# Turning x tiles and attention values by DMA within SBUF instead of on TensorE

### What does this kernel compute?

```python
h = rms_norm(x, pre_norm_g)                    # over 1024 features
proj = h @ w_in                                # 1024 -> 2816
a_u, a_v, sq, sk, sv, mq, z = split(proj)      # 512 512 256 128 128 256 1024
y_a = chunked_spatial_gating(gelu(a_u), gelu(a_v), ...)   # per 128-token chunk: u * (tril(w_s) @ norm(v) + b_s)
y_b = sliding_window_attention(sq, sk, sv, sinks, rel_bias)   # window 128, 4 q heads / 2 kv heads x 64
mk, mv = split(rms_norm(mem, mem_norm_g) @ w_mem_kv)
y_c = memory_cross_attention(mq, mk, mv)       # 4 heads x 64, 256 memory tokens
y = concat(y_a, y_b, y_c) * silu(z)            # 512 + 256 + 256
x = x + rms_norm(y @ w_out, post_norm_g)
```

### What does the change do?

The x tiles from the seventh on (`T_DMA = 6`) are turned by one DMA within SBUF from `xs` into `hT`, issued by the sync engine; the first six tiles and the memory tiles stay on TensorE. As no engine evicts such a tile, the gain of the norm is multiplied in before, along the free axis, by an instruction that reads a copy of the gain on all partitions (`gpreb`, a new load). The attention values are turned by one DMA from `ybc` into a new tile `ycT`, and their product with silu(z) moves from VectorE to the end of GpSimd's step. The buffer that GpSimd's DMAs use for descriptors is set to 8192 bytes. Waits on the old transposes become waits on the DMAs or on GpSimd's product; the spatial product no longer waits for an eviction of x, except once at the start.

```diff
--- before.py
+++ after.py
@@ -24,6 +24,7 @@
 G_V = (4, 6, 11, 12)
 G_U = (8, 9, 10, 13)
 G_Z = (18, 19, 20, 21, 14, 15, 16, 17)
+T_DMA = 6
 PIECES = [(512, 1152), (2176, 2688), (2688, 2816), (0, 512), (1664, 2176), (1152, 1664)]
@@ -50,7 +51,7 @@
 def build_program():
-    nc = bass.Bass("TRN2", target_bir_lowering=False)
+    nc = bass.Bass("TRN2", target_bir_lowering=False, dynamic_dma_scratch_size=8192)
     def din(name, shape):
         return nc.dram_tensor(name, list(shape), F32, kind="ExternalInput").ap()
@@ -176,6 +183,11 @@
     def xa_tile(n):
         return tO if n == 3 else xa[n % 3]
+    def tr_count(n):
+        return 16 * ((n - T_DMA) // 2 + 1)
     def sync(q):
@@ -221,11 +234,25 @@
                 q.dma_start(out=out_d[n * P:(n + 1) * P, :], in_=xd[n % 2][:]).then_inc(d_out[n % 2], 16)
             n = step + 1
             if 0 <= n < NT:
+                q.wait_ge(v_pvs, n + 1)
+                q.wait_ge(v_pvm, n + 1)
+                if n >= 2:
+                    q.wait_ge(g_yc, n - 1)
+                q.dma_start(out=ycT[n % 2][:], in_=ybc[n % 2][:], transpose=True).then_inc(d_ycT[n % 2], 16)
                 if n >= 2:
                     q.wait_ge(d_out[n % 2], 16 * (n // 2))
                 else:
                     q.wait_ge(v_bias, 1)
                 q.dma_start(out=xd[n % 2][:], in_=x_d[n * P:(n + 1) * P, :]).then_inc(d_xd[n % 2], 16)
+            n = step + 8
+            if n < NT:
+                s, t = divmod(n, 4)
+                q.wait_ge(v_xs, seq_x(n) + 1)
+                if s >= 2 and t == 0:
+                    q.wait_ge(p_pj, (s - 1) * GPS)
+                q.dma_start(out=hT[s % 2][:, :, t * P:(t + 1) * P], in_=xs[n % 2][:], transpose=True).then_inc(d_tr[n % 2], 16)
         for i in range(2):
             q.wait_ge(d_out[i], 16 * (NT // 2))
@@ -272,7 +299,10 @@
         def project(s, j):
             if j == 0:
-                q.wait_ge(v_hT, seq_x(4 * s + 3) + 1)
+                q.wait_ge(v_hT, seq_x(min(4 * s + 3, T_DMA - 1)) + 1)
+                if s:
+                    for i in range(2):
+                        q.wait_ge(d_tr[i], tr_count(4 * s + 2 + i))
             if s == 0 and j in (0, 4, 7, 8, 14, 18):
                 q.wait_ge(d_win[(0, 4, 7, 8, 14, 18).index(j)], 16)
             if j in G_V:
@@ -345,8 +375,8 @@
         def spatial(n):
             q.wait_ge(v_vhat, n + 1)
-            q.wait_ge(v_hT, seq_x(min(n + 6, NT - 1)) + 1)
             if n == 0:
+                q.wait_ge(v_hT, seq_x(4) + 1)
                 q.wait_ge(v_wsT, 1)
             else:
                 q.wait_ge(v_pvm, n)
@@ -362,7 +392,7 @@
             vcur = Vaug[s % 3][:, t, :, :]
             q.wait_ge(v_E, 2 * n + 2)
             if n:
-                q.wait_ge(v_ctr, n)
+                q.wait_ge(v_pvs, n)
             else:
                 q.wait_ge(v_hT, seq_x(5) + 1)
             q.wait_ge(a_pj, s * GPS + G_SV + 1)
@@ -386,18 +416,10 @@
                                  rhs=mvaug[s // 4][:, mb, h, 0:65], start=(mb == 0), stop=(mb == 1))
             r.then_inc(p_pvm, 1)
-        def y_transposes(n):
-            q.wait_ge(v_pvs, n + 1)
-            q.wait_ge(v_pvm, n + 1)
-            v = bk[B_S1][:, 0:256].bitcast(BF16).rearrange("p (k c) -> p k c", k=4)
-            for c in range(4):
-                r = q.transpose(out=v[:, c, :], in_=ybc[n % 2][:, c * P:(c + 1) * P], identity=ident_bf[:])
-            r.then_inc(p_ctr, 1)
         def out_project(n, half):
             if half == 0:
                 q.wait_ge(g_ya, n + 1)
-                q.wait_ge(v_ctr, n + 1)
+                q.wait_ge(g_yc, n + 1)
             if n == 0:
                 q.wait_ge(d_wout[half], 16)
@@ -466,17 +488,10 @@
                 project(s, j + 3)
                 if part == 0:
                     mem_logits(s, 0)
-            if has_n:
-                y_transposes(n)
             if has_b:
                 project(s, j + 4)
             if step >= 0:
                 out_project(step, 1)
-            if step + 8 < NT:
-                q.wait_ge(v_hT, seq_x(step + 8))
-                if has_n:
-                    q.wait_ge(v_pvm, n + 1)
-                transposes(seq_x(step + 8), B_S0)
             if has_b and part in (0, 3):
                 project(s, j + 5)
@@ -485,7 +500,10 @@
         def square(ja, tile):
             if ja >= 2:
-                q.wait_ge(p_tr, ja - 1)
+                if ja - 2 >= seq_x(T_DMA):
+                    q.wait_ge(d_tr[ja % 2], tr_count(ja - 6))
+                else:
+                    q.wait_ge(p_tr, ja - 1)
                 q.wait_ge(g_ra, ja - 1)
             q.activation(out=xs[ja % 2][:], in_=tile[:], func=AF.Square, accum_out=ssA[ja % 2][:]).then_inc(a_sq, 1)
@@ -635,6 +653,14 @@
             q.tensor_scalar(out=xs[ja % 2][:], in0=tile[:], scalar1=rrA[ja % 2][:, 0:1], scalar2=None,
                             op0=ALU.mult).then_inc(v_xs, 1)
+        def normalise_x(n):
+            if n == T_DMA:
+                q.wait_ge(d_gpreb, 16)
+            q.wait_ge(g_rr, seq_x(n) + 1)
+            q.scalar_tensor_tensor(out=xs[n % 2][:], in0=xa[n % 3][:], scalar=rrA[n % 2][:, 0:1], in1=gpreb[:],
+                                   op0=ALU.mult, op1=ALU.mult).then_inc(v_xs, 1)
         def hT_out(ja, bank, gam, dst, col):
             q.wait_ge(p_tr, ja + 1)
             v = bk[bank][:].bitcast(BF16).rearrange("p (k c) -> p k c", k=8)
@@ -725,7 +749,7 @@
             q.reciprocal(out=rden[i][:], in_=den[i][:]).then_inc(v_rden, 1)
             q.wait_ge(v_rden, n + 1)
             if n >= 2:
-                q.wait_ge(p_ctr, n - 1)
+                q.wait_ge(d_ycT[n % 2], 16 * (n // 2))
             q.tensor_tensor(out=ybc[i][:, 0:256].rearrange("p (h d) -> p h d", h=4), in0=o[:, :, 0:64],
                             in1=rden[i][:].unsqueeze(2).to_broadcast([P, 4, 64]), op=ALU.mult).then_inc(v_pvs, 1)
@@ -737,16 +761,6 @@
             q.wait_ge(v_rdm, n + 1)
             q.tensor_tensor(out=ybc[i][:, 256:512].rearrange("p (h d) -> p h d", h=4), in0=o[:, :, 0:64],
                             in1=rdm[i][:].unsqueeze(2).to_broadcast([P, 4, 64]), op=ALU.mult).then_inc(v_pvm, 1)
-        def y_out(n):
-            s, t = divmod(n, 4)
-            q.wait_ge(p_ctr, n + 1)
-            q.wait_ge(a_pj, s * GPS + G_Z[7] + 1)
-            if n >= 3:
-                q.wait_ge(p_out, 2 * (n - 2))
-            v = bk[B_S1][:, 0:256].bitcast(BF16).rearrange("p (k c) -> p k c", k=4)
-            q.tensor_tensor(out=yT[n % 3][:, 4:8, :], in0=v, in1=sz47[s % 2][:, :, t * P:(t + 1) * P],
-                            op=ALU.mult).then_inc(v_ctr, 1)
         def out_scale(n, half):
             hs = slice(half * 512, (half + 1) * 512)
@@ -825,7 +839,7 @@
             if step >= 0:
                 out_scale(step, 0)
             if step + 8 < NT:
-                normalise(seq_x(step + 8), xa_tile(step + 8))
+                normalise_x(step + 8)
             if has_b and part == 1:
                 vhat_out(4 * s)
                 stats(4 * s + 1)
@@ -840,12 +854,8 @@
                 vhat_out(4 * s + 2)
             elif has_b and part == 3:
                 gate_z(s, 1)
-            if has_n:
-                y_out(n)
             if step >= 0:
                 out_scale(step, 1)
-            if step + 8 < NT:
-                hT_x(step + 8, B_S0)
             if has_b and part == 2:
                 vhat_out(4 * s + 3)
             elif has_b and part == 3:
@@ -888,6 +898,15 @@
                 q.wait_ge(p_out, 2 * (n - 2))
             q.tensor_tensor(out=yT[n % 3][:, 0:4, :], in0=tA[n % 2][:].rearrange("p (g c) -> p g c", g=4),
                             in1=gu[s % 2][:, :, t * P:(t + 1) * P], op=ALU.mult).then_inc(g_ya, 1)
+        def y_out(n):
+            s, t = divmod(n, 4)
+            q.wait_ge(d_ycT[n % 2], 16 * (n // 2 + 1))
+            q.wait_ge(a_pj, s * GPS + G_Z[7] + 1)
+            if n >= 3:
+                q.wait_ge(p_out, 2 * (n - 2))
+            q.tensor_tensor(out=yT[n % 3][:, 4:8, :], in0=ycT[n % 2][:], in1=sz47[s % 2][:, :, t * P:(t + 1) * P],
+                            op=ALU.mult).then_inc(g_yc, 1)
         def out_rms(n):
             r, ss = r2[n % 2], ss2[n % 2]
@@ -946,6 +965,8 @@
                 out_rms(step)
             if has_n and part == 3:
                 gate(n)
+            if has_n:
+                y_out(n)
     with nc.Block() as block:
         @block.tensor
```

More of the change, by code:

```diff
@@ L64, in build_program @@
     gmem_d = din("gmem", [P, 8])
+    gpreb_d = din("gpreb", [P, D])
     gpost_d = din("gpost", [P, D])
@@ L91, in build_program @@
     gmem = sb("gmem", [P, 8])
+    gpreb = sb("gpreb", [P, D])
     gpost = sb("gpost", [P, D])
@@ L124, in build_program @@
     ybc = ring("ybc", [P, 512], BF16, 2)
+    ycT = ring("ycT", [P, 4, P], BF16, 2)
     yT = ring("yT", [P, 8, P], BF16, 3)
@@ L147, in build_program @@
     d_x3 = sem("d_x3")
+    d_tr = [sem(f"d_tr{i}") for i in range(2)]
```

(18 more changed lines are left out.)

### Where does the old version spend its time?

How to read it: one execution, slowest core, us unless ns; L and a number is a source line. 1 busy time by engine, 2 the same in 40 slices (tenths; PEclk the granted TensorE clock), 3 DMA queues, 4 the chain that set the end, 5 groups by cost and what they waited for, 6 DMA issues and landing times.

```text
span 632.4 us, 12227 instructions; the slowest of 8 cores (628.0 to 632.4 us)
## 1 busy us (share of the span) xinstructions
PE 533.3 (84%) x3428; PEld 262.4 (41%) x3428; DVE 369.1 (58%) x1010; ACT 338.9 (54%) x580; POOL 166.9 (26%) x284
## 2 busy tenths in 40 slices
PE   0646597998999899998999899989998999997564
PEld 0315343453445444453445344534453444543221
DVE  0514515557765767566766586577657664785532
ACT  2323326664665575675657575757665765574110
POOL 5303102223231341232232223232313321333110
PEclk9987869998999999998999899999999999998866
DMA  8999972021222122223222213212322112122221
GB/s 188 219 254 201 196 128 68 34 79 57 95 106 101 68 101 101 101 101 102 100 101 101 85 58 134 100 61 101 102 100 85 52 66 68 67 99 73 75 89 67
DMA packets 25556, 64.58 MB, mean 102 GB/s; under 512 B 3473, under 2 KB 11793, under 8 KB 25490
## 3 DMA queue, kind: packets, MB, share of 16 engines
q1 hardware_dynamic: 16130, 54.88, 25.2%
q0 software_dynamic: 9360, 8.91, 10.2%
HBM read 55.92 MB, written 16.78 MB: 115 GB/s over the span
## 4 chain that ended last, share of the span: by engine, by line
PE 62%; DVE 12%; issue 8%; DMA 7%; ACT 6%; POOL 3%; DVEq 1%; ACTq 0%; POOLq 0%
PE bk L252 26%; PE bk L409 15%; PE bk L259 8%; DMA sb_wmem_bf<-wmem 7%; DVE sb_hT L641 3%; DVE sb_tO L759 2%; PE bk L268 2%; DVE sb_vhat L685 2%; POOL sb_rs L881 2%; PE bk L342 2%; ACT L514 1%; PE bk L354 1%; ACT sb_junk L580 1%; PE bk L239 1%; DVE sb_xs L635 1%
## 5 line engine op out<-in xcount | busy, mean ns | idle before, releaser
L252 PE MATMUL bk<-sb_hT,sb_win_bf 128*128 128x512 bf16 x1088 | 257.5, 381 | 6.4 <-ACT sb_sztmp L525 3.4
L252 PEld LDWEIGHTS bk<-sb_hT,sb_win_bf 128*128 128x128 bf16 x1088 | 99.2, 98 | 110.4 <-issue 12.7
L409 PE MATMUL bk<-sb_wout_bf,sb_yT 128*128 128x512 bf16 x512 | 132.5, 406 | 10.0 <-DVE sb_tO L759 6.8
L759 DVE TENSOR_TENSOR sb_tO<-bk,sb_gpost 128x512 f32<-128x512 f32 x64 | 44.0, 687 | 71.9 <-ACT sb_junk L580 71.7
L409 PEld LDWEIGHTS bk<-sb_wout_bf,sb_yT 128*128 128x128 bf16 x512 | 50.1, 102 | 78.4 <-issue 30.0
L580 ACT ACTIVATE sb_junk<-bk 128x512 bf16<-128x512 f32 x64 | 38.2, 598 | 66.2 <-PE bk L409 66.1
L259 PE MATMUL bk<-sb_win_bf,sb_hT 128*128 128x512 bf16 x256 | 67.8, 413 | 1.2 <-DMA sb_win_bf<-win 1.2
L889 POOL TENSOR_TENSOR sb_yT<-sb_tA,sb_gu 128x512 bf16<-128x512 f32 x32 | 51.2, 1599 | 57.8 <-DVE sb_tA L704 45.3
L490 ACT ACTIVATE sb_xs<-sb_xa 128x1024 bf16<-128x1024 f32 x35 | 37.0, 1056 | 25.5 <-DMA sb_xa<-mem 14.0
L869 POOL TENSOR_SCALAR sb_rrA<-sb_ssA 128x1 f32<-128x1 f32 x36 | 6.9, 192 | 160.4 <-ACT sb_xs L490 158.9
L714 DVE TENSOR_TENSOR sb_E<-sb_E,sb_EBT 128x512 bf16<-128x512 f32 (+1 forms) x64 | 45.8, 756 | 0.2 <-ACT sb_E L558 0.2
(11 more groups left out here) (84 smaller groups left out, 650.5 us busy)
## 6 DMA issues: line engine op xcount, KB each, us to landing
sb_xd<-x SPq DMA_DIRECT2D x32, 512.0 KB, 4.3
out<-sb_xd SPq DMA_DIRECT2D x32, 512.0 KB, 2.6
sb_xa<-x SPq DMA_DIRECT2D x31, 512.0 KB, 5.5
sb_win_bf<-win POOLq DMA_DIRECT2D x4, 1024.0 KB, 55.3
sb_xa<-mem SPq DMA_DIRECT2D x4, 512.0 KB, 14.9
sb_wout_bf<-wout POOLq DMA_DIRECT2D x2, 1024.0 KB, 38.6
sb_win_bf<-win POOLq DMA_DIRECT2D x1, 1280.0 KB, 20.0
sb_wmem_bf<-wmem POOLq DMA_DIRECT2D x1, 1024.0 KB, 46.1
```

Of the source, the lines that this page charges most:

```text
L252: r = q.matmul(out=o[:], lhsT=win_bf[:, k, col:col + P], rhs=hT[s % 2][:, k, :], start=(k == 0), stop=(k == 7))
L409: r = q.matmul(out=bk[B_D][:], lhsT=yT[n % 3][:, k, :], rhs=wout_bf[:, k, half * 512:(half + 1) * 512], start=(k == 0), stop=(k == 7))
L759: q.tensor_tensor(out=tO[:, hs], in0=bk[B_D][:], in1=gpost[:, hs], op=ALU.mult).then_inc(v_o, 1)
```

### How fast was the old version?

| what | before |
|---|---|
| time, median of 3 (lowest, highest) | 633.59 us (633.45, 635.3) |
| the profiled execution: its own time | 633.93 us |
| the profiled execution: span of its slowest core | 632.4 us |
| TensorE matmul busy over the span | 533.3 us (84%) |
| VectorE, ScalarE, GpSimd busy over the span | 369.1, 338.9, 166.9 us |
| 300 to 420 us: TensorE, VectorE, ScalarE, GpSimd busy of 120 us | 112.39, 79.11, 74.99, 34.11 us |
| 300 to 420 us: granted TensorE clock, DMA share, GB/s | 0.99, 0.27, 93 |

### What was predicted before the run?

The prediction took TensorE to bound the kernel where the change acts, busy 112.39 of 120 us. From 633.6 us it subtracted 53 for removed transposes and wait and added 27 for new waits: 607.6, predicted as 608 us, between 586 and 642.

### What happened to the run time?

Change in run time: -4.5%.

The changed kernel takes 606.0 us (605.12 to 606.76, 4 runs) against 634.44 us in the same runs (633.45 to 636.35): ratio 0.9548, 95% interval 0.9518 to 0.9578, 28.4 us faster.

What follows compares the result with a forecast made beforehand.

Steps and rivals of the forecast that it cites:

- GpSimd's product: Values' product on GpSimd, behind the output's norm and every fourth step the gate: delays the output product, 10 us.
- The wait of the spatial product: In TensorE's stream, the spatial product's wait on the eviction of the turned x tile goes: about 25 us in all.
- TensorE's removed work: Transposes leaving TensorE's stream: 0.61 us per step for x, 0.39 for y; 28 us for 26 x and 32 y tiles.
- Late x tiles: Before the projection in every fourth step, x's DMA queues behind a residual load: 2.5 us stall in seven groups, 17 us.
- The strongest way to the other side: If a turning DMA lands 12 us after issue, x comes 8.5 us late in seven groups: 651 us; slower overall 0.26.

### Why was the prediction right, and which of its terms were not?

The forecast of 608 us (586 to 642) met 606.0 us. It said that 53 us would leave TensorE's stream (28 us of transposes, 25 us of a wait) and that 27 us would come back as new waits. The total held in part by luck, because terms that were too large and too small met. By its own terms the forecast gave the x tiles' part 24 us (16 of transposes and 25 of the wait, less 17 for late tiles) and the values' part 2.5 us (12.5 of transposes less 10 for GpSimd's product); alone, the first gained 47 us, and the second, put on top of it, cost 18.

**Main cause.** The spatial product no longer waits for VectorE to evict the turned x tile. In the trace before, TensorE stood 26.4 us in 13 such waits, in its in-order stream, with projections behind it; in the kernel after there is none of these waits. With the x tiles alone on DMAs the kernel took 588.9 us (0.926 of the time before). When VectorE's pass and the wait alone were given back to that kernel, it took 641 us, 1% more than the kernel before, with 40.1 us of waits on that pass, more than the 26.4 of before. When TensorE's 8 transposes per tile alone were given back, it took 599.2 us and kept 0.058 of the 0.074 that the x part gains. So of some 47 us about 37 are the eviction and its wait, and 10 are TensorE's work, give or take 4. No run gives VectorE its pass back without the wait, so the experiments do not part these two; the traces do for the most part. The kernel with the transposes given back runs the same 3428 matmuls as the kernel before in a span shorter by 34.4 us: 26.4 us are the wait that went, 6.3 us are the same matmuls at a higher clock, and only 1.7 us are other idle time.

**The wait of the spatial product, forecast at 25 us: right in kind, too small.** Its removal was worth the 26.4 us of idle time and, by the comparison above, some 6 us of faster matmuls: standing still can cost TensorE more than its length, because it comes back at a lower clock. In the kernel with the wait given back, the timeline and the windows around one stall (granted clock behind the busy times) read:

```profile
309.01 0.58 PE L380 MATMUL bk<-sb_wsT_bf,sb_vhat 128*128 128x128 bf16 x4 [2.22 <-DVE sb_evT L878]
309.40 3.34 PE L275 MATMUL bk<-sb_hT,sb_win_bf 128*128 128x512 bf16 x8
```

```profile
309.00:312.70 3.70, 3.69 (x14) 1.46 (x14) 3.69 (x10) 0.00 (x0) 0.00 (x0) 0.55 0.13 52
312.70:316.00 3.30, 3.30 (x24) 1.59 (x24) 1.34 (x5) 2.82 (x4) 0.00 (x0) 1.00 0.49 169
```

A projection of 8 matmuls, 1.89 us elsewhere, takes 3.34 us after the stall, near the lower of TensorE's two levels (1.2 of 2.4 GHz), and from 312.70 on the granted clock is 1.00 again. The Trainium skill's page "TensorE: Matmul & The Clock Gate", Part 1, says that TensorE's clock is gated to half by recent idleness; this trace agrees, with 0.55 in that stretch.

**TensorE's removed work, forecast at 28 us: too large.** It was read from busy rows, 0.61 us per x tile or 16 us; given back alone, the work of the x tiles cost 10.4 us, and in the trace the next matmul starts 0.45 to 0.55 us after a tile's first transpose. The 12.5 us of the values' transposes never appeared as gain: with the x part in place and the product on VectorE, the values' DMA gives 0.931 of the time before, their transposes 0.926.

**Late x tiles, forecast at 17 us: the mechanism was right, the size nearer 12, and its origin was overlooked.** TensorE waits 11.9 us in 7 times for a turned x tile, and the tile does queue behind the residual load. But that load stands there because the sync engine first waits for the values, to issue their DMA: with the values back on TensorE the load is issued 3.0 to 3.6 us ahead of the tile instead of 0.6 to 0.8 us, the turned tile lands in 3.1 instead of 5.0 us, and the wait is 1.6 us in all.

**GpSimd's product, forecast at 10 us: right in kind, too small.** The output product waits 20.2 us for it, 15.7 of these after 500 us, where steps have no projections left to cover it. There the timeline of the kernel after shows:

```profile
537.25 1.18 SPq L242 DMA_TRANSPOSE sb_ycT<-sb_ybc  x1
...
542.62 0.31 POOL L916 TENSOR_SCALAR sb_r<-sb_ss 128x1 f32<-128x1 f32 x1 [10.98 <-ACT sb_junk L598]
...
544.70 2.00 POOL L899 TENSOR_TENSOR sb_yT<-sb_tA,sb_gu 128x512 bf16<-128x512 f32 x1 [0.64 <-DVE sb_gu L715]
546.66 2.27 POOL L908 TENSOR_TENSOR sb_yT<-sb_ycT,sb_sz 128x512 bf16<-128x512 bf16 x1
...
549.18 3.48 PE L431 MATMUL bk<-sb_wout_bf,sb_yT 128*128 128x512 bf16 x8 [5.31 <-POOL sb_yT L908]
```

The DMA of the values had been issued at 537.25, and such a DMA lands in 2.5 us (median). It is GpSimd's program order that makes the product late: GpSimd first waits until 542.6 to begin the output's norm, then computes the gate, and only then the product. The stall again slows the next 8 matmuls (3.48 instead of 1.89 us, at a granted clock of 0.54). With the product put back on VectorE and both DMAs kept, the kernel took 591.4 and 594.4 us, 15 us less. The forecast judged this path by a step with projections, from which the tail differs.

**In all.** The x part gains 47 us, and the values' part, neutral alone (ratio 1.0001), gives back 18 us on top of it; the difference is about the 28.4 us measured. The strongest way to the other side, DMAs that land after 12 us, did not come: they took 2.5 and 5.0 us.

### What carries over to other kernels?

Price a transpose on the matmul engine by the wait that its eviction puts into the in-order stream, not by its matmuls: here the eviction with its wait was worth about 37 us and the matmuls about 10. When work moves to an idler engine or queue, look at what stands ahead of it in that program order, also in the last steps, where nothing covers it; an engine that waits before it issues one transfer delays every later one. And change the parts one by one: one half of this change was worth more than the whole.

### What did the runs show of the hardware?

Idle time of TensorE can cost more than its length: with 40.1 us of added stalls, the same matmuls were busy 14.4 us longer (525.9 against 511.5 us). Not every stall does so; in the kernel before, a stall of 1.33 us at 304.5 was followed by a projection of 1.89 us.

A DMA that turns a tile occupies the DMA engines longer than a plain one, by the time that its packets took. With the x part alone the hardware queue's share rose from 25.2% of 632.4 us to 36.2% of 586.0 us, which is 52.8 us of all 16 engines for 6.8 MB of turned tiles and the 0.5 MB gain (62.22 less 54.88 MB), some 7 us per MB against 159.4 us for 54.88 MB or 2.9 us per MB before. With the values alone on DMAs it was 6.4 us per MB (29.3% of 635.4 us and 4.2 MB more). The issue of a 128x1024 tile's DMA holds the sync engine 1.22 us (median) and 4.08 us at 295.93, in the fourth step shown with the result; it stood right behind a 512 KB load there, but so did most of the others, so what held it is open. Plain issues took mostly 0.3 to 0.5 us.

GpSimd's product and VectorE's passes hold each other up. The residual pass of VectorE, which reads two SBUF operands, took 1278 ns before, 1282 ns with the product on VectorE, 1535 ns with the values' part alone, and on average this in the kernel after:

```profile
L779 DVE SCALAR_TENSOR_TENSOR sb_xd<-sb_tO,sb_r,sb_xd 128x1024 f32<-128x1024 f32 x32 | 49.2, 1538 | 13.3 <-POOL sb_r L921 11.5 <-DVE sb_tO L773 1.8
```

The Trainium skill's page "GPSIMD Engine Reference", section 1 (Specifications), says that GpSimd shares its SBUF interfaces with VectorE and contends with instructions that read two SBUF inputs; this trace agrees, with 2.05 us for the pass at 320.28 beside a product at 320.10, against 1.28 us without one.

The later one pays. From 100 to 600 us in the kernel after, this pass overlaps a 128x512 product of GpSimd 18 times. Where the product started first (11 times), it took about 1.15 us and the pass 1.93 to 2.06 us; where the pass started first (7 times), it kept 1.28 us and the product, that of the gate, took 2.00 us, against 1.15 us at 548.90 with no pass beside it. The late product of the timeline above is such a case: it took 2.27 us at 546.66, beside passes of VectorE that had begun at 546.64 and kept their 1.28 us.
